# Hybrid mLSTM and gating block on eight cores: feed-forward weight halves issued by SyncE instead of ScalarE, the left-over ones behind the sweep

## The chip, the cores and the metric

One Trainium2 chip, all 8 cores, one batch element on each core, no traffic between cores. Times are device microseconds (us) of the slowest core. The kernel before takes 2291.46 us (median of 3 runs, 2289.52 to 2292.76). TensorE, VectorE, ScalarE, GpSimd and SyncE are PE, DVE, ACT, POOL and SP below.

## The reference

For x of shape (8, 4096, 1024) in float32, each batch element is computed as

```
h   = adaLN(RMSNorm(x));  z = h @ w_in                  # (4096, 8208)
A   = bidirectional mLSTM(q, k, v, gates)  4 heads x 256, causal both ways
B   = gelu(u) * (w_s @ layernorm(gelu(v)))  chunks of 128 positions
x   = x + g1 * ((sig(ga) * A * sig(o) + sig(gb) * B) @ w_out)
h2  = adaLN(RMSNorm(x))
x   = x + g2 * (relu(h2 @ w1)^2 @ w2)                   # w1 1024x4096, w2 4096x1024
out = RMSNorm(x)
```

## The kernel before, in words

**Stages.** Every engine has a program of its own, written out by hand, and the engines meet at semaphores. (1) Projections of u, v and the gates, 32 tiles of 128 tokens. (2) The mLSTM, steps t = 0 to 159. Head h runs forward in steps 32h to 32h+31 and backward in steps 32h+32 to 32h+63, so the last 32 steps (128 to 159) hold only the last head's backward sweep: "the last sweep". (3) The feed-forward part: 16 groups g = 15 down to 0 of 256 tokens, in 32 slices ft of the hidden width; in slice ft, PE does `ffn1` of slice ft+2 and `ffn2` of slice ft. Group 15 (n = 0) gets its input (the output projection `mix_out`, the norm, the transposed `h2T`) during the last sweep. While group 15 runs, group 14 is made ready: `mix_out(14, s_, hh)` stands in PE's program behind slices ft = 10, 11, 12, 13, and reads `mT`, a transpose that SP's `turn_mix(14, s_)` makes by DMA.

**Weights of the feed-forward part.** w_out, w1 and w2 are cast to bf16 in DRAM earlier (POOL's queue, finished before the last sweep). From there they come into SBUF in 36 halves of 512 KB: 4 of w_out, 16 of w1, 16 of w2. Their room is freed step by step in the last sweep, so a planner (`place`, L419) gives each a class k: class k below 9 is free once `numB` of step 128 + 4k - 1 is done, class 9 once the last step's output store has landed (`free_class`, L594). `halves` (L632) is the list sorted by class. `at_half` (L635) gives a half to step t from 132 on, if its class is at most (t - 130) // 4. That comes to 21 halves in steps 132 to 158 (w_out in 132 to 135, then w1 and w2 of chunks 0 to 3, and the first half of w1 chunk 4), and 15 halves are left over. These are the second half of w1 chunk 4, w2 chunk 4, w1 and w2 chunk 5 (classes 7 and 8: 7 halves), then chunks 6 and 7 (class 9: 8 halves, several cut into 2 or 4 DMAs). The 15 make 25 DMAs.

```
632: halves = [(0, "o", c, m) for c in range(2) for m in range(2)]
636: for t in range(132, LAST):
637:     if halves[len(at_half)][0] <= (t - 130) // 4:
638:         at_half[t] = halves[len(at_half)][1:]
```

**Who issues what around the change.** ACT issues all 36 halves: in step t of the last sweep at the end of its step, behind `square_h(t)` and ahead of the next step's `gate_act` (L1268), and the left-over 15 one per slice from ft = 2 of group 15 (L1287). ACT has a DMA queue of its own (q10 in the profile). SP issues all other loads and stores there (q1), in the last sweep per step t: `forward_load(t+4)` (128 KB of the forward result, wanted by DVE's `join` of step t+4), `mixa_store(t-1)` (64 KB, whose buffer `gated_h(t+3)` overwrites), at t = 131 four loads of 256 KB, at t = 132 and 133 the two x tiles of group 15 (512 KB each), at 137 and 138 `turn_mix(15, .)`, at 138 the row g1 (512 KB), at 149 and 153 `turn_h2(15, .)`, the DMA transposes that `h2_affine(15, .)` of ACT and DVE wait for in steps 155 and 156. Behind the sweep SP has `mixa_store(159)`, the rows g2 and normf (512 KB each, class 9), and then for group 15: `turn_mix(14, 0)`, `turn_mix(14, 1)`, `load_xg(14, .)`, `load_mix(13, .)`, `turn_h2(14, .)`.

Lines of helpers: L69 matmul, L77 activation, L86 tensor_tensor, L90 scalar_tensor_tensor, L81 tensor_scalar, L116 the DMA of every engine, L121 the DMA transpose, L59 a wait.

Of the kernel before, what the change touches and what calls it, by code (L numbers as in the profile page):

```python
# [147 lines left out]
def build_program():  # L148
# [46 lines left out]
    with es:  # L195
# [413 lines left out]
        def load_half(e, kind, c, m):  # L609

            if kind == "o":
                e.wait_ge(*fcast[8]("o", 1, 1))
                free_class(e, 0)
                e.dma(wos_b[c][:, 4 * m:4 * m + 4, :], wo_d[c][:, 4 * m:4 * m + 4, :]).then_inc(wo_in[c].up("w" if m else m), 16)
                return
            held, of, sem, w = (w1p, w1_d, w1_in, 8) if kind == "1" else (w2p, w2_d, w2_in, 4)
            e.wait_ge(*fcast[c]("2", c, 1))
            n_ = len(held[c])
            if n_ == 1:
                p_, k = held[c][0]  # L620
                free_class(e, k)
                hf = slice(m * w // 2, (m + 1) * w // 2)
                e.dma(p_[:, hf, :], of[c][:, hf, :]).then_inc(sem[c].up("w" if m else m), 16)
            for q_ in range(m * n_ // 2, (m + 1) * n_ // 2) if n_ > 1 else ():
                p_, k = held[c][q_]
                v = w // n_
                free_class(e, k)
                e.dma(p_, of[c][:, q_ * v:(q_ + 1) * v, :]).then_inc(sem[c].up("w" if q_ == n_ - 1 else q_), 16)
# [3 lines left out]
        halves = [(0, "o", c, m) for c in range(2) for m in range(2)]  # L632
        for k, c, kind in sorted((max(k for _, k in (w1p if kind == "1" else w2p)[c]), c, kind) for c in range(8) for kind in "12"):
            halves += [(k, kind, c, m) for m in range(2)]
        at_half = {}  # L635
# [351 lines left out]
        def scalar_program(e):  # L987
# [246 lines left out]
            for t in range(LAST + 1):  # L1234
                n, m = t // 4, t % 4
                F, B = at_step("F", t), at_step("B", t)
                now, last = piece(t), piece(t - 1)
                if t < 32:

                    if m in (1, 2):  # L1240
                        v_back(n + 1, m - 1)
                    if m == 3:
                        k_store(n + 1)
                    conv_mid(*now)
                    silu(*last)
                    forward_out(t)
                    continue
                if B:
                    gate_act(t)
                if n + 1 < 32 and m in (1, 2):  # L1250
                    v_back(n + 1, m - 1)
                if F and F[1] != 30:
                    forward_out(t)
                if F and cbf_by("F", t) is act:
                    state_copy("F", t)
                if 127 <= t < LAST:
                    state_copy("B", t + 1)
                if now[0] < 32:
                    conv_mid(*now)
                if last[0] < 32:  # L1260
                    silu(*last)
                if B:
                    square_h(t)
                if F and F[1] == 30:
                    forward_out(t)
                if m == 3 and n + 1 < 32:
                    k_store(n + 1)
                if t in at_half:  # L1268
                    load_half(e, *at_half[t])
                if t == 145:  # L1270
                    square_r(g0, 0)
                if t == 149:
                    square_r(g0, 1)
                if t in (155, 156):
                    for kc in range(2 * (t - 155), 2 * (t - 155) + 2):
                        h2_affine(g0, kc)
# [3 lines left out]
            for n, g in enumerate(order_g):  # L1280
                nx = order_g[n + 1] if n + 1 < NG else None
                for ft in range(32):
                    if ft + 2 < 32:
                        relu_sq(n, ft + 2)
                    elif nx is not None:
                        relu_sq(n + 1, ft - 30)
                    if n == 0 and 2 <= ft < 2 + len(halves) - len(at_half):  # L1287
                        load_half(e, *halves[len(at_half) + ft - 2][1:])
                    if n and ft in (2, 3):
                        final_square(order_g[n - 1], ft - 2)  # L1290
                    if nx is not None:
                        if ft == 13:
                            square_r(nx, 0)
                        if ft == 19:
                            square_r(nx, 1)
                        if 24 <= ft < 28:
                            h2_affine(nx, ft - 24)
                if nx is not None:
                    for hh in range(2):
                        e.wait_ge(*pe("f2", g, 31, 1))  # L1300
                        if n:
                            e.wait_ge(*out_s[1](order_g[n - 1], 1))
                        e.activation(tf_b[1][:, hh * 512:(hh + 1) * 512], bk[6 + hh], AF.Copy).then_inc(act.up("ev", g, hh))
# [691 lines left out]
        def sync_program(e):  # L1995
# [129 lines left out]
            def mixa_store(t):  # L2125
                h, i, j = at_step("B", t)
                e.wait_ge(*dve("mxo", t))
                e.dma(mixa_d[i * 128:(i + 1) * 128, h * 256:(h + 1) * 256], mxo[t % 4]).then_inc(mxo_s[t % 4].up(t), 16)
# [8 lines left out]
            def load_mixa(g, s_):  # L2137
                i = 2 * g + s_
                if g < g0:
                    e.wait_ge(*ht_s[s_](g + 1))  # L2140
                for h in range(NH):
                    t = 32 * (h + 1) + 31 - i
                    e.wait_ge(*mxo_s[t % 4](t))
                e.dma(mai[s_], mixa_d[i * 128:(i + 1) * 128, :]).then_inc(mai_s[s_].up(g), 16)
# [21 lines left out]
            def load_vec(v, dst, src, k, **kw):  # L2166
                if k is not None:
                    free_class(e, k)
                for n in range(8):
                    for j in range(4):  # L2170
                        e.wait_ge(*mod_out_s[j](7))
                e.dma(dst, src, **kw).then_inc(vec_in[v].up("v"), 16)

            for t in range(LAST + 1):
                F, B = at_step("F", t), at_step("B", t)
                if t == 1:
                    load_og(0)
                if t == 2:
                    load_vec(1, A2p, mod_d[4096:5120].rearrange("(c p) -> p c", p=128), None, allow_slow_non_contiguous=True)
                    load_vec(2, B2p, mod_d[3072:4096].rearrange("(c p) -> p c", p=128), None, allow_slow_non_contiguous=True)  # L2180
                if t % 32 == 23 and t < 96:
                    load_qkv(e, t // 32 + 1, (1,))
                if t % 32 == 25 and t < 96:
                    load_qkv(e, t // 32 + 1, (0,))
                if t % 32 == 26 and t < 96:
                    load_qkv(e, t // 32 + 1, (2,))
                if t in (63, 95):
                    load_og(t // 32)
                if t == 123:
                    load_og(3)  # L2190
                if t < 128 and at_step("B", t + 2) and at_step("B", t + 2)[1] < 30:
                    forward_load(t + 2)
                if t == 128:
                    forward_load(130)
                    forward_load(131)
                if 128 <= t < LAST - 3:
                    forward_load(t + 4)
                if F and F[1] < 30:
                    forward_store(t)
                if at_step("B", t - 1):  # L2200
                    mixa_store(t - 1)
                if t == 131:
                    free_class(e, 0)
                    for s_ in range(2):
                        load_mix(g0, s_)
                        load_mixa(g0, s_)
                if t in (132, 133):
                    load_xg(g0, t - 132)
                if t == 138:
                    load_vec(0, g1s, mod_d[2048:3072].partition_broadcast(128), g1_k)  # L2210
                if t in (137, 138):
                    turn_mix(g0, t - 137)
                if t in (142, 143):
                    load_mix(g0 - 1, t - 142)
                if t in (149, 153):
                    turn_h2(g0, (t - 149) // 4)
                if t in (153, 157):
                    load_mixa(g0 - 1, (t - 153) // 4)
            mixa_store(LAST)
            load_vec(3, g2s, mod_d[5120:6144].partition_broadcast(128), g2_k)  # L2220
            free_class(e, nf_k)
            e.dma(nfs, nfgb).then_inc(vec_in[4].up("v"), 16)
# [120 lines left out]
```

## Time and profile before

| | us |
|---|---|
| median of 3 runs | 2291.46 |
| the profiled execution's own time | 2294.9 |
| its span, slowest core (core 5) | 2293.3 |
| shortest span of a core (core 0) | 2283.1 |
| PE busy on core 5 | 2172.6 (95%) |
| DVE, ACT, POOL busy | 1341.2, 1057.8, 945.8 |

The span runs from the first to the last instruction of a core; the time of a run is the slowest core's. The projections take until about 480 us, the mLSTM until 1271 us (its last sweep from about 1165 us), and the feed-forward groups the rest, on core 5. The other cores reach the same places some us earlier.

### The profile page before, as it was taken

Reading aid. Unit: us, or ns where it says so; the run is one execution under the profiler, and the core shown is the slowest. Engines: PE = TensorE matmul, PEld = TensorE weight load, DVE = VectorE, ACT = ScalarE, POOL = GpSimd, SP = SyncE. Lnnn points to the kernel's source line nnn. Section 1 sums busy time; section 2 is a strip of 40 time slices with the busy share of each in tenths; the row PEclk is TensorE's granted clock in tenths of the full one; section 3 lists DMA queues with packets and bytes.
Section 4 is the critical chain, followed back from the end, with each engine's and each line's share of the span. In section 5 each row is a group of like instructions: output and inputs, shape, how many; then the busy total and the mean of one; then the engine's idle time right before and its main releaser. Section 6 shows DMA issues by size and latency. Waiting matters only on the chain.

```text
span 2293.3 us, 40808 instructions; the slowest of 8 cores (2283.1 to 2293.3 us)
## 1 busy us (share of the span) xinstructions
PE 2172.6 (95%) x14524; PEld 1305.2 (57%) x14524; DVE 1341.2 (58%) x2917; ACT 1057.8 (46%) x2180; POOL 945.8 (41%) x1094
## 2 busy tenths in 40 slices
PE   5899999989999999999988999999999999999996
PEld 1444444455566566656533566666666666666664
DVE  2767676667788888878877344444343444444432
ACT  3545555567666666666655223333322323233331
POOL 1446666423476666656676222222211222222220
PEclk8899999999999999999999999999999999999998
DMA  9534454323433544554588822221222222222200
GB/s 292 179 105 149 110 147 114 91 61 71 93 82 80 138 97 103 130 112 104 111 203 202 234 74 70 74 69 44 60 70 74 74 74 61 74 70 74 65 29 19
DMA packets 177220, 234.12 MB, mean 102 GB/s; under 512 B 83319, under 2 KB 132023, under 8 KB 172094
## 3 DMA queue, kind: packets, MB, share of 16 engines
q1 hardware_dynamic: 166398, 182.98, 28.0%
q0 software_dynamic: 4000, 29.66, 8.2%
q10 hardware_dynamic: 6624, 18.88, 2.8%
q8 instruction: 120, 1.97, 0.4%
q14 instruction: 78, 0.64, 0.1%
HBM read 195.04 MB, written 78.66 MB: 119 GB/s over the span
## 4 chain that ended last, share of the span: by engine, by line
PE 84%; DVE 5%; DMA 3%; POOL 2%; issue 2%; ACT 2%; SPq 1%; DVEq 0%; ACTq 0%; POOLq 0%
PE ps L69 83%; DVE arena L90 3%; POOL arena L86 2%; ACT arena L77 2%; DVE arena L86 2%; DMA arena<-w_ada 1%; PE ps L73 1%; POOL arena L81 1%; DMA arena<-arena 1%; DMA mixa_d<-arena 1%; SPq L116 0%; DMA arena<-wsT 0%; DMA arena<-wq_d 0%; DMA mix_d<-arena 0%; DVE arena L82 0%
## 5 line engine op out<-in xcount | busy, mean ns | idle before, releaser
L69 PE MATMUL ps<-arena 128*128 128x512 bf16 (+5 forms) x14012 | 2149.9, 320 | 87.1 <-DVE arena L90 19.4
L69 PEld LDWEIGHTS ps<-arena 128*128 128x128 bf16 (+1 forms) x14012 | 1276.9, 98 | 948.1 <-issue 171.1
L86 POOL TENSOR_TENSOR arena<-arena 128x1 f32<-128x1 f32 (+4 forms) x683 | 728.1, 1072 | 1161.3 <-DVE arena L86 535.8
L90 DVE SCALAR_TENSOR_TENSOR arena<-ps,arena 128x256 bf16<-128x256 f32 (+6 forms) x1474 | 583.4, 412 | 643.4 <-ACT arena L77 518.9
L77 ACT ACTIVATE arena<-ps 128x256 f32<-128x256 f32 (+2 forms) x936 | 468.2, 508 | 990.3 <-PE ps L69 942.6
L77 ACT ACTIVATE arena<-arena 128x257 bf16<-128x257 f32 (+8 forms) x591 | 412.4, 716 | 103.6 <-DVE arena L90 44.8
L90 DVE SCALAR_TENSOR_TENSOR arena<-arena 128x256 bf16<-128x256 f32 (+3 forms) x259 | 273.3, 1057 | 37.9 <-POOL arena L86 20.8
L77 ACT ACTIVATE arena<-ps,arena 128x512 f32<-128x512 f32 (+2 forms) x420 | 214.2, 536 | 127.0 <-DVE arena L98 81.5
L86 DVE TENSOR_TENSOR arena<-ps,arena 128x512 bf16<-128x512 f32 (+4 forms) x273 | 158.1, 585 | 148.7 <-PE ps L69 146.3
L81 POOL TENSOR_SCALAR arena<-arena 128x514 bf16<-128x514 f32 (+1 forms) x220 | 146.4, 666 | 164.9 <-ACT arena L77 99.9
L90 DVE SCALAR_TENSOR_TENSOR arena<-arena,ps 128x514 f32<-128x514 f32 x240 | 178.7, 745 | 19.8 <-PE ps L69 18.6
L86 DVE TENSOR_TENSOR arena<-arena 128x2 f32<-128x2 f32 (+4 forms) x134 | 78.2, 586 | 3.5 <-ACT arena L77 3.3
L102 DVE BATCH_NORM_STATS2 arena<-arena 128x6 f32<-128x512 f32 x64 | 44.1, 690 | 34.7 <-ACT arena L77 33.9
L82 DVE TENSOR_SCALAR arena<-arena 128x1 f32<-128x1 f32 (+4 forms) x69 | 47.2, 684 | 15.3 <-DMA arena<-bsp 13.7
L81 DVE TENSOR_SCALAR arena<-arena 128x1 f32<-128x1 f32 (+1 forms) x160 | 35.8, 226 | 31.1 <-ACT arena L77 25.5
L73 PE MATMUL ps<-arena 128*128 128x128 bf16 x512 | 40.5, 224 | 13.8 <-ACT arena L77 5.9
L73 PEld LDWEIGHTS ps<-arena 128*128 128x128 bf16 x512 | 32.5, 100 | 19.7 <-issue 18.4
L77 ACT ACTIVATION_READ_ACCUMULATOR arena<-arena 128x1 f32 x226 | 43.2, 191 | 0.0
L116 POOL DMA_DIRECT2D wq_d<-w_qkv x48 | 27.6, 574 | 3.1 <-DVE arena L90 3.1
L98 DVE RECIPROCAL arena<-arena 128x2 f32<-128x2 f32 (+1 forms) x160 | 25.1, 157 | 0.7
L116 POOL DMA_DIRECT2D w_d<-w x32 | 19.4, 607 | 0.0
L116 POOL DMA_DIRECT2D wg_d<-w_og x32 | 18.9, 590 | 0.0
(14 smaller groups left out, 53.6 us busy)
## 6 DMA issues: line engine op xcount, KB each, us to landing
arena<-x SPq DMA_DIRECT2D x64, 512.0 KB, 6.3
arena<-w_ada SPq DMA_DIRECT2D x8, 2048.0 KB, 11.9
w_d<-w POOLq DMA_DIRECT2D x32, 512.0 KB, 5.6
hf_d<-arena SPq DMA_DIRECT2D x120, 128.0 KB, 2.2
arena<-hf_d SPq DMA_DIRECT2D x120, 128.0 KB, 2.5
out<-arena SPq DMA_DIRECT2D x30, 512.0 KB, 3.8
arena<-w_d ACTq DMA_DIRECT2D x26, 512.0 KB, 6.4
arena<-w_vum SPq DMA_DIRECT2D x12, 1024.0 KB, 17.0
```

Of the source, the lines that this page charges most:

```text
L69: return self.h.matmul(o, l, r, start=start, stop=stop)
L73: return self.h.transpose(o, i, ident)
L77: return self.ride(self.h.activation(o, i, func, **kw), last)
L81: return self.ride(self.h.tensor_scalar(o, i, s1, s2, op0, op1) if op1 is not None else self.h.tensor_scalar(o, i, s1, s2, op0), last)
L82: self.h.tensor_scalar(o, i, s1, s2, op0), last)
L86: return self.ride(self.h.tensor_tensor(o, a, b, op), last)
L90: return self.ride(self.h.scalar_tensor_tensor(o, a, sc, b, op0, op1), last)
L98: return self.ride(self.h.reciprocal(o, i), last)
L102: return self.ride(self.h.bn_stats(o, i), last)
L116: return self.h.dma_start(out=o, in_=i, **kw)
```

## The change

In the last sweep, SP issues each planned half at the end of its own step t, and ACT none. The 15 left-over halves are issued by SP in one go, right behind `mixa_store(159)` and ahead of the rows g2 and normf and of everything that SP does for the feed-forward groups. The plan, the buffers, the waits of each half and the bytes are the same.

```diff
@@ scalar_program
                 if m == 3 and n + 1 < 32:
                     k_store(n + 1)
-                if t in at_half:
-                    load_half(e, *at_half[t])
                 if t == 145:
@@
                     elif nx is not None:
                         relu_sq(n + 1, ft - 30)
-                    if n == 0 and 2 <= ft < 2 + len(halves) - len(at_half):
-                        load_half(e, *halves[len(at_half) + ft - 2][1:])
@@ sync_program
                 if t in (153, 157):
                     load_mixa(g0 - 1, (t - 153) // 4)
+                if t in at_half:
+                    load_half(e, *at_half[t])
             mixa_store(LAST)
+            for half in halves[len(at_half):]:
+                load_half(e, *half[1:])
             load_vec(3, g2s, mod_d[5120:6144].partition_broadcast(128), g2_k)
```

## Rows read from the trace of the kernel before

**Rows 1.** The page: engines' busy time

```profile
PE 2172.6 (95%) x14524; PEld 1305.2 (57%) x14524; DVE 1341.2 (58%) x2917; ACT 1057.8 (46%) x2180; POOL 945.8 (41%) x1094
```

**Rows 2.** Chain that ended last, core 5, 1160 to 1345: start, us, what

```profile
1184.23 11.67 DMA mixa_d<-arena
...
1245.81 11.69 DMA arena<-arena
```

**Rows 3.** Windows, core 5: busy PE, PEld, DVE, ACT, POOL; clock, DMA share, GB/s

```profile
1257.00:1258.00 1.00, 0.00 (x0) 0.00 (x0) 0.40 (x2) 0.41 (x1) 0.00 (x0) 0.50 1.12 422
...
1272.00:1273.00 1.00, 1.00 (x4) 0.33 (x3) 0.14 (x1) 0.00 (x0) 0.00 (x0) 0.50 0.15 38
...
1277.00:1278.00 1.00, 1.00 (x10) 0.83 (x8) 0.00 (x0) 0.00 (x0) 0.00 (x0) 0.89 0.91 291
```

**Rows 4.** ACT's timeline where it waits for that transpose: cores 5, 2

```profile
1257.59 1.09 ACT L77 ACTIVATE arena<-arena 128x256 bf16<-128x256 bf16 x2 [4.95 <-DMA arena<-arena]
...
1256.74 1.09 ACT L77 ACTIVATE arena<-arena 128x256 bf16<-128x256 bf16 x2 [2.34 <-DMA arena<-arena]
```

**Rows 5.** Span of core 2, and PE's timelines (cores 2 and 5), start of group 15

```profile
core 2: 2291.5 us, clock 0.985
...
1270.89 64.71 PE L69 MATMUL ps<-arena 128*128 128x512 bf16 x417 [3.25 <-DVE arena L90]
...
1271.73 65.71 PE L69 MATMUL ps<-arena 128*128 128x512 bf16 x417 [3.25 <-DVE arena L90]
```

**Rows 6.** ACT's timeline, core 5: a step with a half, one without

```profile
1187.88 0.42 ACT L77 ACTIVATE arena<-arena 128x257 bf16<-128x257 f32 x1 [1.29 <-DVE arena L90]
1187.92 0.33 ACTq L116 DMA_DIRECT2D arena<-wo_d  x1
...
1188.36 0.60 ACT L77 ACTIVATE arena<-ps 128x512 f32<-128x512 f32 x1
...
1190.86 0.42 ACT L77 ACTIVATE arena<-arena 128x257 bf16<-128x257 f32 x1 [1.29 <-DVE arena L90]
...
1191.28 0.58 ACT L77 ACTIVATE arena<-ps 128x512 f32<-128x512 f32 x1
```

**Rows 7.** Issue to landing: at 1184.2, 1184.9; 1197.5, 1198.0; 1276.9, 1283.2

```profile
mixa_d<-arena SPq DMA_DIRECT2D x1, 64.0 KB, 11.7
...
arena<-wo_d ACTq DMA_DIRECT2D x1, 512.0 KB, 8.2
...
arena<-mod_d SPq DMA_DIRECT2D x1, 512.0 KB, 6.2
...
arena<-arena SPq DMA_TRANSPOSE x1, 6.7
...
arena<-arena SPq DMA_TRANSPOSE x1, 3.4
...
arena<-arena SPq DMA_TRANSPOSE x1, 11.6
```

**Rows 8.** SP's timeline, core 5, end of the sweep and start of group 15

```profile
1265.49 5.84 SPq L116 DMA_DIRECT2D mixa_d<-arena  x3
...
1276.92 7.51 SPq L121 DMA_TRANSPOSE arena<-arena  x2
```

**Rows 9.** ACT's timeline around `mix_out(14, 0, 0)`, and DVE's first eviction of it

```profile
1292.03 0.39 ACT L77 ACTIVATE arena<-ps 128x256 f32<-128x256 f32 x1 [1.35 <-PE ps L69]
...
1295.50 0.38 ACT L77 ACTIVATE arena<-ps 128x256 f32<-128x256 f32 x1 [3.08 <-PE ps L69]
...
1294.57 0.69 DVE L86 TENSOR_TENSOR arena<-ps,arena 128x512 f32<-128x512 f32 x1 [1.62 <-PE ps L69]
```

**Rows 10.** Windows, core 5 (columns of rows 3): rates of a full DMA queue

```profile
1292.00:1313.00 21.00, 21.00 (x130) 12.60 (x129) 7.58 (x14) 4.28 (x11) 5.27 (x3) 1.00 0.94 316
1280.00:1313.00 33.00, 33.00 (x213) 20.74 (x212) 11.15 (x22) 6.85 (x18) 5.27 (x3) 1.00 0.98 275
...
1295.00:1298.00 3.00, 3.00 (x18) 1.53 (x17) 0.68 (x2) 0.38 (x1) 0.00 (x0) 1.00 1.05 423
```

## The prediction

> **What bounds the kernel now.** I read the page first: PE is busy for 2172.6 of 2293.3 us [rows 1], so time is to be had or lost only where PE stands still, or runs at half clock. Then the chain of waits around the change. In the last sweep it goes round through PE, DVE, ACT and POOL, and twice through a DMA of SP's queue: an output store that took 11.67 us to land, and the transpose `turn_h2(15, 1)`, 11.69 us [rows 2]. Behind the second one PE is empty, then at half clock [rows 3], and ACT waited 4.95 us for it on core 5 and 2.34 us on core 2 [rows 4]. From there to the dense part of group 15 the cores take the same: 1257.59 to 1271.73 on core 5 is 14.1 us, 1256.74 to 1270.89 on core 2 too [rows 4, 5]. So this wait shifts all that follows one for one. In group 15 PE never waits.
>
> **How a queue serves its transfers.** The issue-to-landing rows say it. The store issued at 1184.2 landed at 1195.9; a w_out half that ACT issued 0.7 us later, with eight times the bytes, was in at 1193.1 [rows 7]. The two queues share the engines, and the one with small pieces is the slower. Within SP's queue the order holds: the row g1 issued at 1197.5 landed at 1203.7, and the transpose issued behind it at 1204.7, after 6.7 us, where one with little around it took 3.4 us. A transpose beside ACT's halves took 11.6 us [rows 7].
>
> That is also what the Trainium skill states ("DMA: Bandwidth & Descriptors", Queues, rings and completion order): each DMA engine goes round between the queues packet by packet, and takes each queue's own descriptors in ring order.
>
> **Part 1: 21 halves of the sweep, from ACT to SP.**
> - ACT loses 21 issues of 0.33 us [rows 6]. What of it is on the path is seen between `square_h` and the next `gate_act`: 1188.36 - 1187.88 = 0.48 us with a half, 1191.28 - 1190.86 = 0.42 us without [rows 6]. So 0.06 us a step, 21 x 0.06 = 1.3 us gained. Bounds: nothing, if another engine then ends the loop, and 21 x 0.33 = 6.9 us, which the two steps exclude.
> - SP gains 21 issues of about the same 0.33 us. A sweep step is 2.9 us, and SP issues two transfers of 0.3 to 0.4 us in it, so there is room. The class of a half planned for t was free three steps before, so SP meets no new wait. Behind the half stands `forward_load(t+5)`, which has four steps of slack. Costed at nothing; without that cover it would be 0.33 us a step, 6.9 us.
> - `turn_h2(15, 1)` no longer shares the engines with halves issued after it (at t = 153, 154 and 155). Ahead of it in the queue stands at most the half of t = 152, issued over 3 us earlier, and 512 KB at 316 GB/s [rows 10] are 1.7 us. It should take about the 3.4 us of an undisturbed transpose and land at 1249.2; ACT asks for it 6.8 us after the issue (1257.59 - 4.95 = 1252.64, issue at 1245.81) [rows 2, 4]. The wait goes on every core. The time is that of the slowest: core 5 falls to 2293.3 - 4.95 = 2288.4, core 2 to 2291.5 - 2.34 = 2289.2 [rows 4, 5], and core 2 decides. Gain 2293.3 - 2289.2 = 4.1 us. Bounds: 0 (it lands as late as now) and 4.95.
> - The store of 1184.2 delayed DVE by under 0.8 us on core 5 (a step of 3.7 us instead of 2.9) and hardly on core 2. In one queue it is behind fewer bytes. Taken at 0.1 us, bounds 0 and 0.8.
>
> Part 1 gains 1.3 + 4.1 + 0.1 = 5.5 us.
>
> **Part 2: 15 halves in a burst.** SP issues `mixa_store(159)` until 1265.49 + 5.84 = 1271.33 [rows 8], and then 25 DMAs. The first seven halves are of classes 7 and 8, free at once, and take 7 x 0.33 = 2.3 us to issue; by then the store that class 9 waits for has about landed. Queued behind that wait are the rows g2 and normf, `turn_mix(14, .)` and the x tiles. The burst is 15 x 0.524 = 7.86 MB, the two rows 1.05 MB: 8.91 MB ahead of `turn_mix(14, 0)`. What rate? The same halves, with x tiles among them, went at 316 GB/s in 1292 to 1313, and at 275 GB/s over 1280 to 1313, which has the slow transpose in it; the best 3 us had 423 GB/s [rows 10]. I take 316, the row with the same rows of bytes and no transpose for most of it: 28.2 us. The transpose then adds its 3.4 us and lands at 1271.33 + 28.2 + 3.4 = 1302.9.
>
> PE wants it for `mix_out(14, 0, 0)`. That was evicted at 1294.57, and it lasts as long as ACT's gap grows by: 3.08 - 1.35 = 1.73 us [rows 9]. So it began at 1292.8. Before, the transpose was issued at 1276.9 and in at 1280.3, 12.5 us early [rows 7, 8]. Now PE stands for 1302.9 - 1292.8 = 10.1 us, in the middle of the dense part, with every later instruction of PE behind it. Bounds from the rates: 3.0 us (21.1 us of transfer at 423) and 14.3 us (32.4 us at 275). `turn_mix(14, 1)` is next in the queue, about 1 us later, and wanted two slices later. The x tiles follow within some 4 us and are added after two `mix_out`; no second stall.
>
> After a stop PE starts at the lower of its two levels, 1.2 GHz instead of 2.4. On core 5 it had stood for 3.25 us ahead of 1271.73 [rows 5] and worked at a granted clock of 0.50 from there to 1277.2 [rows 3]: 5.4 us at half speed, 2.7 us lost. I take 2.7 us; if the clock came back at once it would be near nothing.
>
> The Trainium skill has a rule that speaks otherwise (the same page, Issuing engines are not separate DMA queues): all queues end on the same 16 engines, and another issuer saves only the time of issuing. By it alone, part 1 is worth the 1.3 us and no more. It would be the rival "queues make no difference" below.
>
> **Sum.** +10.1 + 2.7 - 5.5 = +7.3 us. Against the profiled execution's own 2294.9 that is 2302.2; it ran 3.4 us above the median of 2291.5, so the median to expect is 2298.8.
>
> **Rivals.**
> - Fast burst. With nothing to share with, the halves go at the 423 GB/s of the best 3 us. The transpose is in at 1271.33 + 21.1 + 3.4 = 1295.8, PE stands 3.0 us and loses 2.7 to the clock: +5.7 - 5.5 = +0.2, 2291.7. Against it: that rate held for 3 us only, on one core just after it had hung back.
> - Queues make no difference. Transfers share the engines whoever issues them, so the transpose of t = 153 is as late as now (the gain is 1.4 us) and `turn_mix(14, 0)` gets through beside the burst in 11.6 us, as the one of 1283.2 did, before PE asks. 2291.5 - 1.4 = 2290.1. Against it: the order of landings in SP's queue.
> - The other side: the burst doesn't hold the transpose up. The place is the head of `mix_out(14, 0, 0)` at slice 10, the price is the whole stall, and all of part 1 stays: 2291.5 - 5.5 = 2286.0. It needs a transpose that overtakes loads of its own queue, or 8.91 MB in 1292.8 - 1271.33 - 3.4 = 18.1 us, which is 492 GB/s; it decides from there. The best 3 us have 423 [rows 10]. For it speaks only that the issue order is known and the service order is inferred.
> - Worse: the burst stalls PE and the transpose of t = 153 is no faster (its lateness was the transpose's own, met with HBM traffic of eight cores). +12.8 - 1.4 = +11.4, 2302.9.
>
> **How the numbers follow.** A measurement of this kernel tells about 0.2% from no change, 4.6 us: 2286.9 and 2296.1. Forecast 0.62, of which 0.07 ends below 2296.1 (a rate above 340 GB/s or so); fast burst 0.10; no difference 0.07; the other side 0.12, of which 0.01 is within; worse 0.09. Slower 0.55 + 0.09 = 0.64, same 0.07 + 0.10 + 0.07 + 0.01 = 0.25, faster 0.11. The range goes from 2289, which takes in the two rivals of no change, to 2304, which takes in the worse one and the forecast at 275 GB/s (14.3 + 2.7 - 5.5 = +11.5, 2303.0). Out of it are the other side and some tails, under 2 in 10.
>
> **What would show it.** In the changed kernel: no DMA of w_d or wo_d on ACT's queue; PE idle for some 10 us about 21 us into group 15, released by DVE or the transpose for `mT`; `turn_mix(14, 0)` issued some 10 us behind the sweep and landing over 15 us later; the clock at 0.50 behind it; the transpose of t = 153 landing in 3 to 5 us and ACT's wait there gone; sweep steps shorter by some 0.06 us; group 15's start spread less over the cores. The forecast is wrong if PE has no gap in group 15, or if ACT still waits in step 155.

## The result, and the profile after

The changed kernel is slower: a median of 2303.78 us against 2292.03 us of the kernel before beside it, and 1.0058 of it by the comparison, 95% interval [1.0035, 1.008]. That is 11.7 us by the medians and 13.3 us by the ratio, where 7.3 us were forecast. A median without more said holds all executions, while the ratios, and the medians called "of the compared executions", leave out those in which a whole die ran much slower at a lower clock, though the 1.0058 still holds two in which some cores did (2329.03 and 2331.01 us), and lies higher for them. The medians of the compared executions are 2302.6 and about 2291.5 us: 11.1 us. By the medians the result is just inside the stated range of 2289 to 2304; by the ratio (1.0058 x 2291.46 = 2304.8) it is just above it.

First the page of the changed kernel, on its slowest core (core 4): its span, the busy times, SP's DMA queue, and the group of PE's matmuls with the idle time ahead of them.

```profile
span 2301.1 us, 40810 instructions; the slowest of 8 cores (2295.4 to 2301.1 us)
...
PE 2172.4 (94%) x14524; PEld 1305.6 (57%) x14524; DVE 1348.6 (59%) x2917; ACT 1056.1 (46%) x2180; POOL 940.0 (41%) x1094
...
q1 hardware_dynamic: 173022, 201.85, 30.8%
...
L69 PE MATMUL ps<-arena 128*128 128x512 bf16 (+5 forms) x14012 | 2149.8, 320 | 95.0 <-DVE arena L86 17.0
```

PE's busy time is that of before [rows 1]; the idle time ahead of this group has grown by 7.9 us, from the 87.1 us of the page of before:

```profile
L69 PE MATMUL ps<-arena 128*128 128x512 bf16 (+5 forms) x14012 | 2149.9, 320 | 87.1 <-DVE arena L90 19.4
```

Where, the timeline of PE on core 4 shows, in the same view as [rows 5] of before:

```profile
1263.88 20.07 PE L69 MATMUL ps<-arena 128*128 128x512 bf16 x124 [3.25 <-DVE arena L90]
1298.49 46.71 PE L69 MATMUL ps<-arena 128*128 128x512 bf16 x293 [14.54 <-DMA arena<-arena]
```

Group 15 starts at 1263.88, earlier than on the slowest cores of before (1270.89 and 1271.73). It runs for 20.07 us, stands for 14.54 us, and goes on when a DMA from SBUF to SBUF, a transpose, has landed. All eight cores have this gap, of 12.1 to 14.5 us, 13.4 us in the mean. SP's timeline on core 4 shows how the transpose came to be so late (the view of [rows 8]):

```profile
1263.17 0.32 SPq L116 DMA_DIRECT2D mixa_d<-arena  x1
1263.54 22.59 SPq L116 DMA_DIRECT2D arena<-w_d  x25
1286.17 0.87 SPq L116 DMA_DIRECT2D arena<-mod_d  x1
1287.09 0.57 SPq L116 DMA_DIRECT2D arena<-nfgb  x1
1287.76 9.46 SPq L121 DMA_TRANSPOSE arena<-arena  x2
```

The 25 DMAs of the burst took 22.59 us to issue, and `turn_mix(14, 0)` was issued at 1287.76, 24.6 us behind the last store. The issues from 1287.7 give its time to landing:

```profile
arena<-arena SPq DMA_TRANSPOSE x1, 10.6
```

It landed at 1298.4. The chain of waits on core 4 has the same three pieces, SP's issues, this DMA, PE:

```profile
1263.54 0.42 SPq L116
...
1287.76 10.60 DMA arena<-arena
1298.49 1.86 PE ps L69 x4
```

The windows of core 4 show the DMA engines' rate while the burst went, and what the gap did to PE's clock (columns as in [rows 3]):

```profile
1263.80:1268.00 4.20, 4.12 (x16) 2.13 (x17) 1.43 (x4) 0.38 (x1) 0.00 (x0) 0.62 0.46 90
1268.00:1272.00 4.00, 4.00 (x29) 2.73 (x28) 0.94 (x3) 0.77 (x2) 0.00 (x0) 0.97 1.01 309
1272.00:1274.00 2.00, 2.00 (x17) 1.42 (x15) 0.75 (x2) 0.38 (x1) 0.00 (x0) 1.00 0.94 344
...
1265.00:1296.00 31.00, 18.95 (x120) 12.00 (x118) 5.45 (x12) 3.84 (x10) 0.00 (x0) 0.83 0.98 289
...
1290.00:1292.00 2.00, 0.00 (x0) 0.00 (x0) 0.00 (x0) 0.00 (x0) 0.00 (x0) 0.50 1.00 347
...
1298.00:1302.00 4.00, 3.51 (x9) 1.30 (x10) 0.00 (x0) 0.00 (x0) 0.00 (x0) 0.50 1.00 324
1302.00:1304.00 2.00, 2.00 (x14) 1.28 (x13) 1.02 (x2) 0.39 (x1) 0.00 (x0) 0.90 0.60 226
```

In its first 4 us the burst moved little (share 0.46, 90 GB/s); from 1265 to 1296 the engines were full (share 0.98) at 289 GB/s. PE stood, fell to its lower clock, and worked at 0.50 from 1298.49 to about 1302.4: 3.9 us, of which half, 2.0 us, is lost.

The sweep did get faster. ACT's timeline around step 155, in the view of [rows 4, 6]:

```profile
1247.39 0.42 ACT L77 ACTIVATE arena<-arena 128x257 bf16<-128x257 f32 x1 [1.29 <-DVE arena L90]
...
1250.29 0.42 ACT L77 ACTIVATE arena<-arena 128x257 bf16<-128x257 f32 x1 [1.29 <-DVE arena L90]
...
1250.70 1.07 ACT L77 ACTIVATE arena<-arena 128x256 bf16<-128x256 bf16 x2
```

A step is 2.90 us, where one with a half of ACT's was 2.98 us before (1190.86 - 1187.88 [rows 6]), and `h2_affine` (the last line) begins with no wait. The transpose of t = 153, issued at 1244.17, landed after 3.9 us:

```profile
arena<-arena SPq DMA_TRANSPOSE x1, 3.9
```

On the eight cores it took 3.2 to 5.6 us, where before it took 6.5 to 12.2 us.

### The profile page after: what moved, and what is told of

It reads as the page before. It is cut to its first block, busy times and chain, and to the rows that moved or that the text cites. A ratio compares the mean times of both kernels' runs of the same rounds, so it can differ in the third digit from the quotient of the medians.

```text
span 2301.1 us, 40810 instructions; the slowest of 8 cores (2295.4 to 2301.1 us)
## 1 busy us (share of the span) xinstructions
PE 2172.4 (94%) x14524; PEld 1305.6 (57%) x14524; DVE 1348.6 (59%) x2917; ACT 1056.1 (46%) x2180; POOL 940.0 (41%) x1094
## 3 DMA queue, kind: packets, MB, share of 16 engines
q1 hardware_dynamic: 173022, 201.85, 30.8%
## 4 chain that ended last, share of the span: by engine, by line
PE 84%; DVE 5%; DMA 2%; POOL 2%; issue 2%; ACT 2%; SPq 2%; DVEq 0%; POOLq 0%; ACTq 0%
PE ps L69 83%; DVE arena L90 3%; ACT arena L77 2%; DVE arena L86 2%; POOL arena L86 2%; SPq L116 2%; DMA arena<-w_ada 1%; PE ps L73 1%; DMA hf_d<-arena 0%; DMA arena<-arena 0%; DMA arena<-wsT 0%; POOL arena L81 0%; DVE arena L82 0%; DVE arena L94 0%; DVE arena L81 0%
## 5 line engine op out<-in xcount | busy, mean ns | idle before, releaser
L90 DVE SCALAR_TENSOR_TENSOR arena<-arena 128x256 bf16<-128x256 f32 (+3 forms) x259 | 280.4, 1084 | 43.5 <-POOL arena L86 22.1
L73 PEld LDWEIGHTS ps<-arena 128*128 128x128 bf16 x512 | 32.5, 100 | 19.7 <-issue 18.4
```

What stands on the lines that cost most here:

```text
L73: return self.h.transpose(o, i, ident)
L90: return self.ride(self.h.scalar_tensor_tensor(o, a, sc, b, op0, op1), last)
```

## The experiments

Nine runs were made. A gap is idle time of PE at `mix_out` of group 14, read from each core's timeline. A ratio is to the kernel before on the same chip.

**Part 1 alone.** The halves of steps 132 to 157 are SP's, that of step 158 and the left-over ones ACT's. (The half of step 158 and the first left-over one count on one semaphore, so one engine has both.)

```diff
@@ scalar_program, against the kernel before
-                if t in at_half:
+                if t in at_half and t >= 158:
@@ sync_program, end of step t
+                if t in at_half and t < 158:
+                    load_half(e, *at_half[t])
```

> Part 1 alone: the halves of steps 132 to 157 on SP's queue, that of step 158 and the left-over ones on ACT's, one per slice as before. My theory (the order within SP's queue, and sharing with ACT's queue, decide): the transpose of t = 153 lands in 3 to 5 us on every core, ACT's wait in step 155 is gone, PE has no gap in group 15, and the kernel is 4 to 7 us faster than before (0.2 to 0.3%). Rival (queues make no difference, only 21 issues of 0.33 us are saved): the transpose still takes 8 to 12 us and the time falls by 1.3 us.

Measured: 2287.63 us, ratio 0.9977 [0.9967, 0.9988], 5.3 us faster (4.6 us by the medians of the compared executions, 2287.51 beside 2292.12). PE's waits on the slowest core, 1245 to 1345, name no DMA:

```profile
PE ps L69 <- DVE arena L90: 4.3, 2, 3.6
PE ps L69 <- ACT arena L77: 1.6, 3, 0.9
PE ps L69 <- DVE arena L86: 0.2, 1, 0.2
```

The transpose of t = 153 took 3.4 to 4.9 us, and no core's ACT waits for it. My theory holds and the rival's 1.3 us fall: they lie outside the interval. One thing expected missed: on core 7 PE stands 0.9 us at `mix_out(14, 1, 0)`, as `turn_mix(14, 1)` took 17.2 us there, beside ACT's left-over halves.

**Part 2 alone.** ACT keeps the halves up to step 157, SP has that of step 158 and the burst.

```diff
@@ scalar_program, against the kernel before
-                if t in at_half:
+                if t in at_half and t < 158:
-                    if n == 0 and 2 <= ft < 2 + len(halves) - len(at_half):
-                        load_half(e, *halves[len(at_half) + ft - 2][1:])
@@ sync_program
+                if t in at_half and t >= 158:
+                    load_half(e, *at_half[t])
             mixa_store(LAST)
+            for half in halves[len(at_half):]:
+                load_half(e, *half[1:])
```

> Part 2 alone: the halves up to step 157 stay with ACT, that of step 158 and the burst are SP's. My theory: PE stands 12 to 15 us at mix_out of group 14, with 2.4 us of half clock behind it, and ACT's wait of up to 5 us in step 155 stays: 15 to 17 us slower than before. Rival (the stall comes from the sweep's halves on SP and not from the burst): no gap of PE in group 15, within 1 us of before.

Measured: 2306.89 us, ratio 1.0057 [1.004, 1.0075], 13 us slower, a little under the 15 to 17 expected; by the medians of the compared executions (2306.89 beside 2292.12) it is 14.8 us. PE's waits on its slowest core, and ACT's line for the transpose of t = 153 there:

```profile
PE ps L69 <- DMA arena<-arena: 12.5, 1, 12.5
PE ps L69 <- DVE arena L90: 6.5, 2, 3.9
```

```profile
1255.58 1.09 ACT L77 ACTIVATE arena<-arena 128x256 bf16<-128x256 bf16 x2 [2.58 <-DMA arena<-arena]
```

The gap is there without the sweep's halves on SP (12.0 to 15.9 us, 13.2 us in the mean of the cores), and the late transpose of t = 153 too, which took 6.7 to 9.3 us. ACT's wait for it was at most 2.6 us in this profile, against up to 5.5 us in that of before. By the ratios the two parts add up badly: 13 - 5.3 = 7.7 us, against 13.3 us for the change, whose ratio is pulled up as told above and whose interval reaches 5 us to either side. By the medians of the compared executions they add up: 14.8 - 4.6 = 10.2 us, against 11.1 us.

**Only the 8 halves around the transpose.** Steps 150 to 157 on SP's queue, all else on ACT's.

```diff
@@ scalar_program, against the kernel before
-                if t in at_half:
+                if t in at_half and not 150 <= t < 158:
@@ sync_program, end of step t
+                if t in at_half and 150 <= t < 158:
+                    load_half(e, *at_half[t])
```

> Only the 8 halves of steps 150 to 157 go to SP's queue, all others stay with ACT. My theory: the gain of part 1 sits at the transpose of t = 153, which these 8 halves surround, so it lands in 3 to 6 us and most of the gain is there: 3 to 6 us faster than before. Rival (the gain is spread over the 21 issues that ACT loses): 8 of 21 of it, under 2 us, and the transpose as late as before.

Measured: 2290.65 us beside 2293.26, ratio 1.0003 [0.9974, 1.0033]: not the 3 to 6 us expected, and with an interval of 7 us to either side the time decides nothing between the theory and its rival. The trace does for the transpose: 3.2 to 4.8 us on all cores, no wait of ACT. But on the slowest core (core 4) a gap has come at `mix_out(14, 1, 0)`:

```profile
PE ps L69 <- DVE arena L90: 4.1, 2, 3.5
PE ps L69 <- DMA arena<-arena: 2.1, 1, 2.1
```

Its `turn_mix(14, .)` goes beside ACT's left-over halves, as in the kernel before; the second of them took 18.4 us on this core. That slack was thinner than I took it for. (It isn't the whole of that core's time: core 0 took 2287.6 us, 0.1 us less, with no such gap.)

**ACT keeps clear of the transpose.** The kernel before with no half planned for steps 152 to 155, so 19 are left over. SP issues none.

```diff
-        for t in range(132, LAST):
+        for t in [*range(132, 152), *range(156, LAST)]:
             if halves[len(at_half)][0] <= (t - 130) // 4:
```

> The kernel before with ACT as the only issuer of the halves, but none planned for steps 152 to 155; the four move back, so that 19 are left over for the slices of group 15. If what made the transpose of t = 153 late is the halves of the other queue beside it: it lands in 3 to 6 us, ACT's wait in step 155 is under 1 us, and the time falls by 3 to 5 us without SP issuing a half. Rival (the cause is ACT as the issuer, or traffic of the other cores): 7 to 12 us to land on several cores as before, and the time as before.

Measured: 2293.98 us beside 2292.19, ratio 0.9993 [0.9983, 1.0003], not the 3 to 5 us expected. On core 1, the slowest, the issues of 1245.3 and of 1275.7:

```profile
arena<-arena SPq DMA_TRANSPOSE x1, 2.8
...
arena<-arena SPq DMA_TRANSPOSE x1, 19.5
```

and PE's waits there:

```profile
PE ps L69 <- DVE arena L90: 3.9, 2, 3.2
PE ps L69 <- DMA arena<-arena: 3.2, 1, 3.2
```

With ACT's halves out of its way the transpose of t = 153 takes 2.7 to 2.9 us on every core, the shortest of all kernels. ACT is still the only issuer of halves here, so it is not ACT as an issuer that makes it late. The other cores stop their halves in the same steps, so this run alone doesn't clear their traffic; part 1 alone does, as there all cores load the same halves in the same steps, and the transpose took 3.4 to 4.9 us. Together they leave halves on the other queue as what made it late.

The gain was lost again, in part at least, at `turn_mix(14, 1)`: on this core it took 19.5 us, about the first 5.4 of them behind `turn_mix(14, 0)`, which took 11.5 us itself, and PE stood for 3.2 us (for 2.2 us on core 6 and 0.4 us on core 4). Core 1 is 5.8 us slower than the next in this profile. Why it took that long isn't shown. The four halves that came back are not it by themselves: ACT issues one half per slice beside `turn_mix(14, .)` in the kernel before too, where the second one took 7.7 to 13.6 us; here it took 10.5 to 19.5, with part 1 alone 7.7 to 17.2.

**The burst behind the x tiles.** The changed kernel, all 15 left-over halves behind `turn_mix(14, .)` and `load_xg(14, .)`.

```diff
@@ sync_program, against the changed kernel (K = 0)
-            for half in halves[len(at_half):]:
+            for half in halves[len(at_half):len(at_half) + K]:
                 load_half(e, *half[1:])
@@ behind the x tiles
+                if n == 0:
+                    for half in halves[len(at_half) + K:]:
+                        load_half(e, *half[1:])
                 if n + 2 < NG:
```

> The changed kernel with all 15 left-over halves moved in SP's program from ahead of the rows g2 and normf to behind turn_mix and the x tiles of group 14. My theory (the place in the queue is the cost, not the burst): turn_mix(14, 0) lands in some 5 us, PE has no gap of over 1 us in group 15, and the kernel is 4 to 7 us faster than before. The burst then ends about 47 us behind the sweep, near where turn_h2 of group 14 is wanted (about 53 us). Rival (the burst's traffic or its class 9 waits cost whatever their place): a stall of several us stays, at mix_out or at h2_affine of group 14, and the time is above before's.

Measured: 2289.94 us, ratio 0.9984 [0.9974, 0.9995], 3.7 us faster. PE waits for no DMA in group 15 on any core. `turn_mix(14, 0)` landed in 3.1 to 6.6 us. The same burst, issued 12.5 to 14 us behind the start of group 15 and not at it, shows no cost in PE's waits.

**7 and 11 halves ahead.** The same edit with K = 7 and K = 11.

> Of the burst, the 7 halves of classes 7 and 8 stay ahead of turn_mix(14, 0), the other 8 go behind the x tiles of group 14. If the cost is the bytes ahead of the transpose: 3.67 + 1.05 = 4.72 MB at the 289 GB/s of the changed kernel are 16.3 us, with 3.2 us around them 19.5 us behind the sweep's end, where PE asks at about 20.4: no gap of over 1 us, and 4 to 7 us faster than before. Rival (the wait of class 9, or the burst's being there at all, is what delays): a gap of 5 us or more stays.

> As the run with 7 ahead, but 11 halves stay ahead. Bytes ahead of the transpose: 5.77 + 1.05 = 6.82 MB, 23.6 us at 289 GB/s, 26.8 us with what lies around: a gap of PE of 6 us (5.0 if these 4 KB and 2 KB rows go at 310 GB/s), and with 2 us of half clock and 5 to 7 us of gain in the sweep 1 to 4 us slower than before. Against the 14.5 us with 15 ahead, that makes some 2 us per half. Rival (a fixed cost of the burst): 12 us or more, as with 15.

Measured: with 7 ahead 2286.53 us, ratio 0.9977 [0.9968, 0.9986], 5.3 us faster; with 11 ahead 2296.78 us, 1.0021 [1.0012, 1.003], 4.8 us slower, a little over the 1 to 4 expected. PE on core 4 with 7 ahead, and PE's waits on core 1 with 11 ahead:

```profile
1265.59 34.58 PE L69 MATMUL ps<-arena 128*128 128x512 bf16 x210 [3.25 <-DVE arena L90]
```

```profile
PE ps L69 <- DMA arena<-arena: 9.1, 1, 9.1
PE ps L69 <- DVE arena L90: 3.9, 2, 3.2
```

With 7 ahead PE runs through the place of the gap on every core but core 3, where it stands 0.6 us. With 11 the gap is 5.0 to 9.1 us, 6.5 in the mean of the cores, and with 15 it was 13.4. So 4 halves are worth 6.9 us, 1.7 us each. Counted from the burst's first issue, `turn_mix(14, 0)` landed after 19.7, 27.3 and 34.2 us in the mean of the cores with 7, 11 and 15 ahead: 8 halves (4.19 MB) in 14.5 us are 289 GB/s, the rate of the full queue above. The cost goes with the bytes ahead, and the rival of a fixed cost falls. With 7 ahead on core 0, `turn_mix(14, 0)` was issued at 1264.2, took 14.1 us, and was in about 1 us before PE asked: that is how near the edge this version lies.

**The change once more.**

> The changed kernel once more, for its size beside the others: 11 to 13 us slower than before, PE's gap 12 to 15 us on every core.

Measured: 2303.72 us beside 2292.19, ratio 1.0066 [1.0039, 1.0094]; gaps of 11.9 to 14.1 us, mean 13.4.

**Other bytes ahead.** The changed kernel, with only the rows g2 and normf moved behind the x tiles.

```diff
@@ sync_program, against the changed kernel
-            load_vec(3, g2s, mod_d[5120:6144].partition_broadcast(128), g2_k)
-            free_class(e, nf_k)
-            e.dma(nfs, nfgb).then_inc(vec_in[4].up("v"), 16)
@@ behind the x tiles, if n == 0
+                    load_vec(3, g2s, mod_d[5120:6144].partition_broadcast(128), g2_k)
+                    free_class(e, nf_k)
+                    e.dma(nfs, nfgb).then_inc(vec_in[4].up("v"), 16)
```

> The changed kernel with all 15 halves ahead as it stands, and only the rows g2 and normf (1.05 MB, no weights) moved behind the x tiles of group 14. If all bytes ahead of the transpose count alike, at the 1.7 us per 0.52 MB that the runs with 7, 11 and 15 halves ahead give, PE's gap falls from a mean of 13.4 us over the cores by 3.4 us to 10.0 us, and the kernel is some 8 to 10 us slower than the kernel before. Rival (the weight halves stall the transpose by themselves, through their waits or small pieces): the gap stays at 12 to 15 us.

Measured: 2299.14 us, ratio 1.0026 [1.0012, 1.004], 6 us slower, less than the 8 to 10 expected. The gap is 8.1 to 11.1 us, 9.4 in the mean; with 2.0 us of half clock and part 1's gain of 5.3 us that makes 6.1 us. The gap of 10.0 us that I expected would have made 6.7 by the same sum, so the 8 to 10 were added up wrongly. On the slowest core:

```profile
PE ps L69 <- DMA arena<-arena: 11.1, 1, 11.1
PE ps L69 <- DVE arena L90: 4.3, 2, 3.6
```

1.05 MB that are no weights took 4.0 us off the gap. It is the bytes in SP's queue that count, whatever they are.

## Why the prediction was right and wrong

The direction and the mechanism were right; one term of the sum was 4.4 us too small.

**The term that failed: "PE stands for 10.1 us".** It was 14.5 us on the slowest core and 13.4 in the mean. Its parts, on core 4:
- The time from the burst's first issue to the landing of `turn_mix(14, 0)` was put at 28.2 + 3.4 = 31.6 us. It was 1298.36 - 1263.54 = 34.8 us. At 289 GB/s, not 316, the 8.91 MB take 30.8 us, 2.6 us more. The rest is what lies around them, the slow start of the burst and the transpose itself: 4.0 us instead of 3.4. The rate I took was measured over a stretch in which the queue was full already, and I had the lower one of 275 in the same rows.
- PE asked 20.4 us behind the burst's first issue, not 21.5 (20.9 in the mean of the cores). It was back at full clock sooner in the first slices of group 15: by the granted clocks of 0.62 and 0.97 above, some 3.4 us at half clock against 5.4 before. That is 1.1 us more of standing. Between the burst's first issue and the landing, all that makes PE faster makes it wait longer.
- 10.1 + 3.2 + 1.1 = 14.4 us.

The stated bound of 14.3 us, at the 275 GB/s of [rows 10], had this size in it; the sum took the faster rate.

**The clock** behind the gap cost 2.0 us (2.7 forecast). **Part 1** was forecast at 5.5 us and measured by itself at 5.3 (4.6 by the medians of the compared executions). With these, 14.5 + 2.0 - 5.3 = 11.2 us, and 11.7 or 11.1 were measured by the medians.

**Step by step.** The transpose of t = 153 in 3.4 us: 3.2 to 5.6 us. ACT's wait gone: on every core. Sweep steps 0.06 us shorter: 2.90 us instead of 2.98. Group 15's start spread less over the cores: 5.9 us instead of 9.0. Issuing halves on SP in the sweep costed at nothing: the run of part 1 alone bears it out. No second stall behind the first: true on all cores. The order in SP's queue, inferred from a few landings before, is shown by the runs with 0, 7, 11 and 15 halves ahead (no gap, none but 0.6 us on one core, 6.5, 13.4 us). One reading behind it was weaker than it looked: the store of 1184.2, which took 11.67 us, had an x tile of 512 KB ahead of it in SP's own queue, issued 2.6 us before, so its lateness was not the other queue's alone. The transposes of t = 153 carry the point without it.

**The rule against it.** The Trainium skill says ("DMA: Bandwidth & Descriptors", Issuing engines are not separate DMA queues) that transfers of all issuers interleave on the same engines and that another issuer only saves issue time. Part 1 alone is worth 5.3 us where issue time was estimated to explain 1.3, so for small transfers beside large ones that rule is not the whole of it here. The same page says (Queues, rings and completion order) that a DMA engine goes round between the queues and takes each queue's own descriptors in order. That fits these runs: the transpose of t = 153 takes 6.5 to 12.2 us beside the other queue's halves, 3.2 to 5.6 us in one queue with them, and `turn_mix(14, 0)` waits out everything that stands ahead of it.

**What I had not priced** is SP itself. It was costed at 0.33 us an issue, and the burst took 22.59 us for 25, 0.90 us each. So the transpose was issued 24.6 us behind the last store and landed 10.6 us later, where I had named some 10 us and over 15 us as signs. It should have made little difference to the landing, as the engines were full (share 0.98) from 1265 to 1296, but nothing else that SP has to issue could have gone out either.

**The better version.** Part 1 with 7 halves of the burst ahead and 8 behind the x tiles (2286.53 us), or with the left-over ones on ACT as before (2287.63 us), both 0.9977, is faster than both kernels. Neither is free of the edge: the first lands `turn_mix(14, 0)` only about 1 us ahead of PE's asking on some cores, and core 3 stood 0.6 us for it; the second has slack there, but core 7 stood 0.9 us at `mix_out(14, 1, 0)`.

## What to carry to other kernels

Before moving a load to another issuer, write down which small, urgent transfers share a queue with it: in one queue they waited here for all bytes issued ahead and hardly for those issued behind, in two queues large transfers crowded them for as long as both ran. A burst is priced as bytes ahead over the rate of a full queue, plus the start of a transfer at each end, against the time at which the next urgent transfer is wanted; what decides is how many of its bytes stand ahead of that transfer, not how many it has. And when a term is a landing time minus the time of the asking, a gain of the waiting engine between the burst's first issue and the landing doesn't help: it adds to the wait.

## What was not expected of the hardware

A long burst slows its own issuer: on core 4 the first three issues took 0.42 to 0.43 us, and the 25 of them 0.90 us in the mean, with single ones of up to 2.7 us, where an issue of a half cost ACT 0.33 us. That the filled-up queue holds SP up is the likely reason; no run isolates it. And a 256 KB transpose took 2.7 to 2.9 us with no half beside it, and up to 12.2 us in the kernel before beside 512 KB loads of the other queue, with the same bytes. On one core of another run it took 19.5 us beside such loads, there behind a second transpose of its own queue.
